# A hybrid S5 / dilated / forgetting attention block in fp32: the u stage in halves, four-operation complex tables on GpSimd, a new order of the first part, and attention scores of two heads interleaved in both row halves

## The chip, the cores and the metric

One Trainium2 chip, 8 cores, one program run on all of them with different data. A time is the device time in microseconds (us) of the slowest core; the time of a kernel is the median of its runs. The profiled execution is one run with the hardware profiler on, shown for its slowest core, core 5.

## The reference

One block over 1024 tokens of width 1024, batch 1, all in fp32. Cut to what is computed:

```python
h = rms_norm(x, g_pre_mix)
u, qkv_dsa, qkv_fox, f_logit = split(h @ w_in, (256, 3*384, 3*384, 6))
# S5 mixer: 16 groups of 16 channels, 64 complex states each
h_t = abar * h_{t-1} + bbar @ u_t          # abar = exp(a * dt), per state
y = gelu(re(c @ h_t) + d_skip * u)
y_ssm = y * sigmoid(y @ w_glu + b_glu)
# dilated attention, 6 heads of 64: windows (128, 1), (512, 4), (2048, 16), joined by a softmax of their lse
# forgetting attention, 6 heads of 64, causal:
log_f = log_sigmoid(f_logit + b_f);  cum = cumsum(log_f)
p = softmax(q @ k.T / 8 + cum[query] - cum[key])
mixed = concat(rms_norm(y_ssm), rms_norm(y_dsa), rms_norm(y_fox)) * g_mix
x = x + rms_norm(mixed @ w_out) * g_post_mix
gate, up = split(rms_norm(x, g_pre_ffn) @ w_gate_up, 2)      # d_ff = 2816
x = x + rms_norm((silu(gate) * up) @ w_down) * g_post_ffn
```

## The kernel before, in words

**Work of a core.** Each core owns 128 of the 1024 query tokens and computes the whole block for them; keys, values and the states that lead up to its tokens are computed from `x_t`, x turned and shifted so that the own tokens are the last ones (`OWN`). Nothing is exchanged between cores. Every fp32 product is made of three: both operands are split into a high part (written by ScalarE as fp32r) and a low part (the rest, by VectorE or GpSimd), and `three` (L1474) issues high·high, high·low and low·high. The trace names a matmul by its lines L1477, L1478, L1479.

**The stages, in TensorE's order.**
1. The u stage (L1502 to L1530): `u = w_u · x` over 8 slices k of the contraction into banks 0 to 3 (n is one of two halves of the output rows, h one of two halves of the 1024 columns). ScalarE writes `op_hi` (high part of x) and `uh` (high part of the weight), VectorE `op_lo` and `ul`; ScalarE squares x and VectorE adds the squares into `rb`. `token_sums` (L1494) sums them over partitions in 8 matmuls of one column; from them come `rs`, the reciprocal root, and by two matmuls of ones with `diag` (L1559) the row `rb` of scales.
2. The queries of the dilated heads (24 matmuls into bank 7), the values of 6 token tiles (`dilated_values`, 24 matmuls each), and among them the S5 part: `ud` is u scaled by `rb`; `mb` and `mt` are products of the powers of abar (`pwb`) and of bbar, made by VectorE, and `two` is a copy from `mt`; transposes lead to `ut`, `mb`, `bbt`, `uot`, `uo`. The small matmuls of L1614 give the state inputs of the prefix, those of L1628 the inputs of the own tokens. VectorE turns them by the tables `e8` and `e1` (`turned_back`), scans, and turns back into `hs`.
3. Keys, scores and outputs. Heads go in 6 pairs: pairs 0 to 2 are dilated, pairs 3 to 5 forgetting. The keys of a pair fill 128 rows (two heads of 64) and come in two halves of columns, `keys(n, b)`: 24 matmuls, then VectorE copies them out (`key_evac`, tile `kf`), ScalarE writes `k_hi`, GpSimd `k_lo`. A unit u is one head of a pair. `scores(u)` (L1656) multiplies 64 rows of queries and keys into two banks, `SCORE_BANK`: 2 and 3 for all units but the last. VectorE's `row_max(u)` adds the bias `fb` and finds the maximum `nm`, ScalarE's `exp_row(u)` writes the probabilities `pr`, TensorE turns them (`transposed(u)`, banks 4 and 5), ScalarE and VectorE split them (`probs_high`, `probs_low`), `outputs(u)` multiplies by the values (bank 6), `out_copy` copies, `turned(u)` turns the result back into bank 7, and `head_out(u)` scales it into `ya`. Dilated units use 704 of 1024 columns, the others all.
4. In between: the queries and values of the forgetting heads, the forget gates (`cumulated`), and the gate of the S5 part (`sgl`, from bank 7).
5. `mixed(k)` (w_out over 8 slices), the split of its input (`mx_hi`, `mx_lo`), then the FFN: `gate_up` and `down` over 11 chunks, with weight panels that ScalarE (`panels_high`) and VectorE (`panels_low`, tile `split_a`) split. This tail is left as it is by the change but for bank numbers.

**What sets the order.** Nothing is scheduled by a program: each engine's order is written out by hand, for stages 3 and 4 as one loop over pairs on TensorE, ScalarE and VectorE each, with `if n == ...` for what comes once. Engines wait for counters by hand-written `wait_ge`. PSUM has 8 banks of 512 columns: scores 2 and 3, probabilities 4 and 5, outputs 6, keys 0 and 1, turned results, queries and the S5 gate 7.

**GpSimd** (from L1343): `coefficient`, `abar_powers`, `input_matrix` (bbar), `table(e8, ...)` for 64 columns, `table(e1, ...)` for the near 4, after the queries the far part of e1; then low parts of key weights (`kw_lo`), of keys and of half the slot weights (`slot_low`). A complex product takes 6 operations (`cmul`, and the body of `table`). VectorE writes the remaining 32 columns of `e8` in six operations after `mb`'s matmuls, ahead of `turned_back` of the prefix.

**SP's queue** (L428 to L518) issues all loads in order, each behind its wait: x and w_u, the weights, then `mix_row`, `xo` and the bias rows of the forgetting heads (`load_bias`), and from L494 the panels.

## Time and profile before

| | |
|---|---|
| Time, median of 3 runs | 376.31 us (375.39 to 377.78) |
| Profiled execution | 375.67 us, span of its slowest core 373.9 us |
| Spans of the 8 cores | 370.7 to 373.9 us, granted clock 0.926 to 0.948 |
| TensorE matmul (PE) busy | 349.0 us, 93% |
| Weight loads (PEld) | 301.7 us, 81% |
| VectorE (DVE) | 265.7 us, 71% |
| ScalarE (ACT) | 196.4 us, 53% |
| GpSimd (POOL) | 109.3 us, 29% |
| DMA | 60.98 MB, mean 163 GB/s |

The span runs from the first to the last instruction of a core; the time has 1.8 us more around it. Busy shares are means over stages with different limits. The granted clock is what TensorE's throttle granted, as a share of 2.4 GHz. A wait is idle time of an engine, put down to what ended it.

### The profile page before, as it was taken

The page shows a single profiled execution, that of the slowest core. Times are in us where ns is not written, and L with a number is a line of the kernel's source. Part 1 is how long each engine was busy: PE and PEld are TensorE (multiplying, and loading weights), DVE is VectorE, ACT ScalarE, POOL GpSimd, SP SyncE. Part 2 cuts the span into 40 slices and gives each one's busy share as a digit, 9 for nine tenths or more (in the row PEclk, how much of TensorE's full clock was granted, in tenths as well). Part 3 has the DMA queues.
Part 4 walks back from the last instruction along what each step waited for, and adds up shares of the span by engine and source line. Part 5 has one row for each costly group of instructions (what it writes and reads, how often), then busy time and mean ns, then how long its engine had stood idle before and what let it go on. Part 6 is the DMA issues. An engine that isn't in the chain of part 4 may idle for free.

```text
span 373.9 us, 5086 instructions; the slowest of 8 cores (370.7 to 373.9 us)
## 1 busy us (share of the span) xinstructions
PE 349.0 (93%) x1878; PEld 301.7 (81%) x1878; DVE 265.7 (71%) x376; ACT 196.4 (53%) x320; POOL 109.3 (29%) x148
## 2 busy tenths in 40 slices
PE   6699779999979999999999999997999999999993
PEld 5478679999859979878999987785788888888882
DVE  3698896999998448754411135778999877777873
ACT  4887636312025744544311134778897666666642
POOL 5899999990258301354000010000000000000000
PEclk9989998999999799999999999999888888888999
DMA  5996300004312501661100199388999999998001
GB/s 91 297 316 229 113 3 0 2 2 151 134 41 73 168 0 20 209 226 58 57 2 0 32 306 344 114 251 263 305 353 331 351 309 329 336 349 301 3 1 56
DMA packets 18989, 60.98 MB, mean 163 GB/s; under 512 B 2312, under 2 KB 4616, under 8 KB 18964
## 3 DMA queue, kind: packets, MB, share of 16 engines
q1 hardware_dynamic: 18964, 60.66, 50.3%
q8 instruction: 15, 0.25, 0.3%
q14 instruction: 10, 0.08, 0.1%
HBM read 60.10 MB, written 0.55 MB: 162 GB/s over the span
## 4 chain that ended last, share of the span: by engine, by line
PE 72%; DVE 19%; issue 3%; DMA 3%; ACT 2%; SPq 1%; DVEq 0%; ACTq 0%
PE ps L1477 21%; PE ps L1478 20%; PE ps L1479 20%; DVE tm L858 4%; DMA xt<-x_t 3%; PE ps L1701 2%; PE ps L1688 2%; DVE zz L1010 2%; DVE hs L858 2%; DVE zz L858 1%; DVE slot_lo L858 1%; DVE e L858 1%; ACT slot_hi L679 1%; PE ps L1876 1%; DVE mb L858 1%
## 5 line engine op out<-in xcount | busy, mean ns | idle before, releaser
L1477 PE MATMUL ps<-slot_hi,op_hi 128*128 128x384 f32 (+1 forms) x120 | 41.9, 349 | 0.0
L1326 POOL TENSOR_TENSOR k_lo<-kf,k_hi 128x512 fp32r<-128x512 f32 (+2 forms) x11 | 16.8, 1530 | 85.4 <-ACT k_hi L604 85.4
L1478 PE MATMUL ps<-slot_lo,op_hi 128*128 128x384 f32 (+1 forms) x120 | 41.1, 342 | 0.0
L1479 PE MATMUL ps<-slot_hi,op_lo 128*128 128x384 f32 (+1 forms) x120 | 40.8, 340 | 0.0
L1477 PE MATMUL ps<-op_hi,kw_hi 128*128 128x512 f32 (+2 forms) x96 | 36.4, 379 | 1.8 <-DVE kf L858 1.7
L1478 PE MATMUL ps<-op_lo,kw_hi 128*128 128x512 f32 (+2 forms) x96 | 35.2, 366 | 0.0
L1479 PE MATMUL ps<-op_hi,kw_lo 128*128 128x512 f32 (+2 forms) x96 | 35.2, 366 | 0.0
L969 DVE SCALAR_TENSOR_TENSOR vs<-ps,rn,vs 128x384 fp32r<-128x384 f32 x14 | 8.6, 617 | 28.3 <-ACT vs L580 28.0
L604 ACT ACTIVATE k_hi<-kf 128x512 fp32r<-128x512 f32 (+2 forms) x12 | 6.7, 561 | 36.0 <-DVE kf L858 36.0
L858 DVE TENSOR_TENSOR split_a<-panel_raw,split_a 128x1024 fp32r<-128x1024 f32 x21 | 24.9, 1217 | 1.0 <-ACT split_a L703 1.0
L1477 PEld LDWEIGHTS ps<-slot_hi,op_hi 128*128 128x128 f32 x120 | 22.9, 191 | 0.3 <-issue 0.2
L1478 PEld LDWEIGHTS ps<-slot_lo,op_hi 128*128 128x128 f32 x120 | 23.0, 191 | 0.0
L1479 PEld LDWEIGHTS ps<-slot_hi,op_lo 128*128 128x128 f32 x120 | 22.9, 190 | 0.0
L1477 PEld LDWEIGHTS ps<-op_hi,kw_hi 128*128 128x128 f32 x96 | 18.9, 197 | 4.6 <-issue 1.9
L580 ACT ACTIVATE vs<-ps,rn 128x384 fp32r<-128x384 f32 x14 | 8.1, 579 | 26.7 <-PE ps L1479 26.7
L703 ACT ACTIVATE split_a<-panel_raw 128x1024 fp32r<-128x1024 f32 x21 | 21.4, 1053 | 0.0
L1479 PEld LDWEIGHTS ps<-op_hi,kw_lo 128*128 128x128 f32 x96 | 18.8, 196 | 2.5
L1478 PEld LDWEIGHTS ps<-op_lo,kw_hi 128*128 128x128 f32 x96 | 18.9, 197 | 2.1
L831 ACT ACTIVATE hid_hi_t<-ps 128x256 fp32r<-128x256 f32 x11 | 4.2, 385 | 30.0 <-PE ps L1876 30.0
L858 DVE TENSOR_TENSOR pt<-ps,pt 128x512 fp32r<-128x512 f32 (+1 forms) x24 | 14.3, 619 | 8.0 <-ACT pt L664 7.8
L1477 PE MATMUL ps<-split_a,h_hi 128*128 128x512 f32 x44 | 19.0, 432 | 0.0
L1479 PE MATMUL ps<-split_a,h_lo 128*128 128x512 f32 x44 | 18.9, 430 | 0.0
(343 smaller groups left out, 1004.7 us busy)
## 6 DMA issues: line engine op xcount, KB each, us to landing
panel_raw<-w_panels SPq DMA_DIRECT2D x30, 512.0 KB, 9.4
more<-w_panels SPq DMA_DIRECT2D x14, 512.0 KB, 12.1
raw_d<-w_panels SPq DMA_DIRECT2D x14, 512.0 KB, 12.0
xt<-x_t SPq DMA_DIRECT2D x7, 512.0 KB, 12.1
raw_m<-w_panels SPq DMA_DIRECT2D x7, 512.0 KB, 11.2
kw_raw<-w_k SPq DMA_DIRECT2D x6, 512.0 KB, 4.2
fb<-cum_scratch SPq DMA_DIRECT2D x6, 512.0 KB, 6.7
raw_h<-w_panels SPq DMA_DIRECT2D x5, 512.0 KB, 12.2
```

The lines of the kernel that those rows point to most:

```text
L580: act.activation(vs[:, m, :, 0:DH], ps[:, bank, 0:ATT_W].rearrange("p (h d) -> p h d", d=DH), ACT.Copy, scale=rn[:, m:m + 1]).then_inc(v_h ...
L604: act.activation(k_hi[:, n % 2, cols], kf[:, 0:cols.stop - cols.start], ACT.Copy).then_inc(k_high, 1)
L703: act.activation(panel(i)[0], raw(i), ACT.Copy).then_inc(panel_high, 1)
L858: return dve.tensor_tensor(out, a, b, op)
L969: dve.scalar_tensor_tensor(out=vs[:, m, :, DH:2 * DH], in0=ps[:, bank, 0:ATT_W].rearrange("p (h d) -> p h d", d=DH), scalar=rn[:, m:m + 1] ...
L1010: return dve.tensor_tensor_scan(out=row, data0=decay[:].rearrange("p j c -> p (j c)"), data1=row, initial=0.0, op0=ALU.mult, op1=ALU.add)
L1326: return pool.tensor_tensor(out, a, b, op)
L1477: pe.matmul(out, w_hi, x_hi, start=first, stop=False)
L1478: pe.matmul(out, w_hi, x_lo, start=False, stop=False)
L1479: return pe.matmul(out, w_lo, x_hi, start=False, stop=last)
L1688: last = pe.transpose(ps[:, 4 + b, tok(m % 4)], pr[:, tok(m)], ident[:])
L1701: last = pe.matmul(ps[:, 6, 0:2 * P], vs[:, m, u % NH, :], pt[:, m].rearrange("p a n -> p (a n)"), start=m == seen_tiles(u, 0).start, stop ...
```

## The change

**The u stage.** x and its splits come in halves for k = 0 and 1. u's parts are split ahead of x's. TensorE's matmuls of a slice go by kind (uh·op_hi for all sides, then ul·op_hi, then uh·op_lo), each kind behind a wait for what it reads; six matmuls of `ident` follow k = 0, and all 8 token sums stand ahead of the last two matmuls.

**Behind it.** All 24 query matmuls come before `diag`'s, the first values in two parts; VectorE makes `ud` ahead of `mb` and `mt`; ScalarE writes the first half of `slot_hi` ahead of the logarithm of `rs`.

**GpSimd.** `times` makes a complex product in four operations on both parts at once. `e8` is written for all 96 columns on GpSimd, and VectorE's six operations go. The temporary `far_tmp` shares memory with `bbt`, so ScalarE's copy of `bbt` waits for the new counter `e1_near`.

**Attention.** Units 0 to 3 keep `scores(u)`; pairs 2 to 5 use `pair_scores(n)`, which interleaves the matmuls of both units, one in rows 0 to 63, one in rows 64 to 127; the odd unit writes banks 0 and 1. Keys from (3, 1) on all go to bank 7, `turned` to bank 4 (behind the reading of the next unit's probabilities), `mixed` to banks 7 and 3. The loop over pairs is written out on all three engines in a new order. `keys(1, 1)` comes ahead of `scores(0)`; the biases are computed behind `row_max(4)`; SP loads two bias rows ahead of `mix_row` and `xo`; VectorE splits panel 5 ahead of `mx_lo` for k = 5. The diff, cut:

```diff
@@ input_parts
-            return [half(0), half(1)] if k == 0 else [slice(0, SEQ)]
+            return [half(0), half(1)] if k < 2 else [slice(0, SEQ)]
-        SCORE_BANK = [2] * (UNITS - 1) + [0]
-        VF_BANK = [(0, 1, 7)[m % 3] for m in range(NT)]
+        SCORE_BANK = [0 if u % 2 and u >= 2 * PAIRED else 2 for u in range(UNITS)]
+        VF_BANK = [(2, 3, 0)[m % 3] for m in range(NT)]
+        QT_BANK = (7, 3)
+        Z_BANK = (7, 3)
...
         def key_psum(n, b):
-            return ps[:, b if n else 7 - b, key_bank(n, b)]
+            if n == 0:
+                return ps[:, 7 - b, key_bank(n, b)]
+            return ps[:, b if (n, b) < (PAIRED + 1, 1) else 7, key_bank(n, b)]
...
@@ block.sync
-            sync.dma_start(mix_row[:], gain_rows[0].partition_broadcast(P)).then_inc(mix_in, 16)
-            sync.dma_start(xo[:], x_own).then_inc(tail_rows_in, 16)
             load_bias(1)
             sync.wait_ge(max_done, NH)
             load_bias(0)
+            sync.dma_start(mix_row[:], gain_rows[0].partition_broadcast(P)).then_inc(mix_in, 16)
+            sync.dma_start(xo[:], x_own).then_inc(tail_rows_in, 16)
...
@@ block.scalar
             act.wait_ge(s5_pe, S5_PE["bbt_mm"] + 1)
+            act.wait_ge(s5_pool, S5_POOL["e1_near"] + 1)
             act.activation(bbt[:].rearrange("p r n s -> p (r n) s"), quarters(7), ACT.Copy).then_inc(s5_act, 1)
...
@@ block.vector
-            dve.wait_ge(s5_pe, S5_PE["mb_mm"] + 4)
-            rest = NC - ST
-            w_re, w_im = (wp[:, r, 9, :].unsqueeze(2).to_broadcast((P, NJ, rest)) for r in range(2))
-            tt(e8[:, 0, :, ST:NC], e8[:, 0, :, 0:rest], w_re, ALU.mult)
...
+            key_evac(3, 0)
+            probs_low(3)
+            norm_mean(dve, link, SSM, SSM_W)
+            cumulated()
+            row_max(4)
+            biases()
+            head_out(2)
+            row_max(5)
+            probs_low(4)
+            key_evac(3, 1)
...
+            panels_low(5, 6)
             for k in range(5, KT):
                 mixed_low(k - 3, slice(k, k + 1), ps[:, MIX_BANK[k - 5], 0:P].unsqueeze(1))
-                if k == 5:
-                    panels_low(5, 6)
...
@@ block.gpsimd
+            def times(out, a, b_re, b_im, t):
+
+                tt(out, a, b_re, ALU.mult)
+                link(tt(t, a, b_im, ALU.mult))
+                tt(out[:, 0], out[:, 0], t[:, 1], ALU.subtract)
+                link(tt(out[:, 1], out[:, 1], t[:, 0], ALU.add))
...
-            table(e8, 3, ST)
+            table(e8, 3, NC)
             pool.sem_inc(s5_pool, 1)
             near = TS // 2
             table(e1, 1, near)
+            pool.sem_inc(s5_pool, 1)
...
@@ block.tensor
+            for k in range(KT):
+                for sides in ([0], [1]) if k < 2 else (range(2),):
+                    pe.wait_ge(uf_high, u_part(k) + 1)
+                    pe.wait_ge(x_high, inputs_by(k, sides[-1]))
+                    projected(uh, op_hi, k, sides, first=k == 0)
+                    pe.wait_ge(uf_split, u_part(k) + 1)
+                    projected(ul, op_hi, k, sides)
+                    pe.wait_ge(x_split, inputs_by(k, sides[-1]))
+                    if k == KT - 1:
+                        projected(uh, op_lo, k, [0], last=True)
+                        token_sums()
+                        projected(uh, op_lo, k, [1], last=True).then_inc(u_mm, 1)
+                    else:
+                        projected(uh, op_lo, k, sides)
+                if k == 0:
+                    keep_busy(6)
...
+            def pair_scores(n):
+
+                pe.wait_ge(q_split, n // 3 + 1)
+                pe.wait_ge(exp_done, 2 * n)
...
+                for b in range(2):
+                    pe.wait_ge(k_low, 2 * n + b + 1)
...
+                    for i, (q_part, k_part) in enumerate(((q_hi, k_hi), (q_hi, k_lo), (q_lo, k_hi))):
+                        for s in range(2):
+                            last = pe.matmul(out[s], q_part[rows_[s], n % 3, :], k_part[rows_[s], n % 2, cols], start=i == 0,
+                                             stop=i == 2 and not causal)
...
+                last.then_inc(qk_done, 2)
...
             def transposed(u):
...
+                if u >= 2:
+                    pe.wait_ge(y_done, u - 1)
...
             def turned(u):
                 pe.wait_ge(ot_done, u + 1)
+                pe.wait_ge(pt_low, 2 * min(u + 2, UNITS))
...
+            pair_scores(4)
+            keys(5, 0, range(KT // 2, KT))
+            turned(6)
+            outputs(7)
+            transposed(8)
+            keys(5, 1, range(KT // 2))
+            turned(7)
+            keys(5, 1, range(KT // 2, KT))
+            outputs(8)
...
+            transposed(9)
+
+            pair_scores(5)
+            turned(8)
+            outputs(9)
+            transposed(10)
+            pe.transpose(ps[:, 2, 0:P], ya[:, tok(2)], ident[:]).then_inc(mix_mm, 1)
+            pe.wait_ge(mix_split, 1)
             mixed([0])
```

**Three places of the new order.** First TensorE in the u stage, from the second half of k = 0 into k = 1. Before (`op_hi`, `op_lo` are the parts of x, `uh`, `ul` of the weight; a row stands for one matmul unless it has a count):

```order
L1510 MATMUL ps<-op_hi,ul 128x512 [waits uf_split]
L1510 MATMUL ps<-op_hi,ul 128x512
L1513 MATMUL ps<-op_lo,uh 128x512 [waits x_split]
L1513 MATMUL ps<-op_lo,uh 128x512
L1477 MATMUL ps<-op_hi,uh 128x512 [waits x_split,uf_split]
L1478 MATMUL ps<-op_lo,uh 128x512
L1479 MATMUL ps<-op_hi,ul 128x512
L1477 MATMUL ps<-op_hi,uh 128x512
L1478 MATMUL ps<-op_lo,uh 128x512
```

And now:

```order
L1537 MATMUL ps<-op_lo,uh 128x512 [waits x_split]
L1537 MATMUL ps<-op_lo,uh 128x512
L1516 MATMUL ps<-ident 128x128 x6
L1537 MATMUL ps<-op_hi,uh 128x512 [waits x_high,uf_high]
L1537 MATMUL ps<-op_hi,uh 128x512
L1537 MATMUL ps<-op_hi,ul 128x512 [waits uf_split]
L1537 MATMUL ps<-op_hi,ul 128x512
L1537 MATMUL ps<-op_lo,uh 128x512 [waits x_split]
L1537 MATMUL ps<-op_lo,uh 128x512
```

A slice's three products of one side stood together behind waits for all parts; now the products with the high part come first and each kind has its own wait, with the `ident` matmuls between the slices.

Then VectorE behind the low parts of the value weights (`slot_lo`), where `ud` is what TensorE's transposes read. Before:

```order
L858 TENSOR_TENSOR slot_lo<-slot_raw,slot_hi 128x1560 [waits w_high] x2
L858 TENSOR_TENSOR mb<-pwb,bbar 128x1024 [waits s5_pool]
L858 TENSOR_TENSOR mb<-pwb,bbar 128x1024
L858 TENSOR_TENSOR mt<-mb 128x1024 [waits dve_chain]
L858 TENSOR_TENSOR ud<-ps,rb 128x2x320 [waits u_mm,sq_done,rb_done,dve_chain]
L858 TENSOR_TENSOR ud<-ps,rb 128x384
L858 TENSOR_TENSOR ud<-ps,rb 128x2x320
L858 TENSOR_TENSOR ud<-ps,rb 128x384
L858 TENSOR_TENSOR mb<-pwb,bbar 128x1024 x2
L858 TENSOR_TENSOR mt<-mb 128x1024 [waits dve_chain]
L985 COPY two<-mt 128x512 [waits dve_chain]
```

And now:

```order
L895 TENSOR_TENSOR slot_lo<-slot_raw,slot_hi 128x1560 [waits w_high] x2
L895 TENSOR_TENSOR ud<-ps,rb 128x2x320 [waits sq_done,u_mm,rb_done]
L895 TENSOR_TENSOR ud<-ps,rb 128x384
L895 TENSOR_TENSOR ud<-ps,rb 128x2x320
L895 TENSOR_TENSOR ud<-ps,rb 128x384
L895 TENSOR_TENSOR mb<-pwb,bbar 128x1024 [waits s5_pool]
L895 TENSOR_TENSOR mb<-pwb,bbar 128x1024
L895 TENSOR_TENSOR mt<-mb 128x1024 [waits dve_chain]
L895 TENSOR_TENSOR mb<-pwb,bbar 128x1024 [waits dve_chain]
L895 TENSOR_TENSOR mb<-pwb,bbar 128x1024
L895 TENSOR_TENSOR mt<-mb 128x1024 [waits dve_chain]
L1022 COPY two<-mt 128x512 [waits dve_chain]
```

The four operations of `ud` moved ahead of two `mb` products and one `mt`; nothing else changed place here.

Last TensorE at the scores of forgetting units: unit 6 of pair 3 before (`k_hi`, `q_hi` and the low parts, `mask_b` the causal mask), then the first matmuls of the keys that follow:

```order
L1477 MATMUL ps<-k_hi,q_hi 128x512 [waits k_low,exp_done,q_split]
L1478 MATMUL ps<-k_lo,q_hi 128x512
L1479 MATMUL ps<-k_hi,q_lo 128x512
L1477 MATMUL ps<-k_hi,q_hi 128x512 [waits k_low]
L1478 MATMUL ps<-k_lo,q_hi 128x512
L1479 MATMUL ps<-k_hi,q_lo 128x512
L1675 MATMUL ps<-mask_b,ident_b 128x128 x2
L1477 MATMUL ps<-op_hi,kw_hi 128x512 [waits k_evac]
L1478 MATMUL ps<-op_lo,kw_hi 128x512
L1479 MATMUL ps<-op_hi,kw_lo 128x512
```

And now the pair scores of pair 3, for units 6 and 7 together:

```order
L1706 MATMUL ps<-k_hi,q_hi 128x512 [waits k_low,exp_done,q_split]
L1706 MATMUL ps<-k_hi,q_hi 128x512
L1706 MATMUL ps<-k_lo,q_hi 128x512 x2
L1706 MATMUL ps<-k_hi,q_lo 128x512 x2
L1706 MATMUL ps<-k_hi,q_hi 128x512 [waits k_low]
L1706 MATMUL ps<-k_hi,q_hi 128x512
L1706 MATMUL ps<-k_lo,q_hi 128x512 x2
L1706 MATMUL ps<-k_hi,q_lo 128x512 x2
L1711 MATMUL ps<-mask_b,ident_b 128x128 x4
L1509 MATMUL ps<-op_hi,kw_hi 128x512 [waits kw_split]
L1510 MATMUL ps<-op_lo,kw_hi 128x512
L1511 MATMUL ps<-op_hi,kw_lo 128x512
```

Each product stands twice in a row, once for each unit, and one wait for the exponential of the unit before serves both units.

## Rows read from the trace of the kernel before

**Rows 1.** The page, part 2: TensorE's granted clock in 40 slices, tenths.

```profile
PEclk9989998999999799999999999999888888888999
```

**Rows 2.** Busy time by stage: window, busy us and count per engine, clock, DMA.

```profile
core 5: us, PE busy (x) PEld busy (x) DVE busy (x) ACT busy (x) POOL busy (x), PEclk, DMA share, GB/s
...
39.00:54.00 15.00, 10.96 (x56) 9.36 (x56) 14.71 (x17) 9.19 (x16) 14.61 (x17) 1.00 0.21 71
...
142.60:177.30 34.70, 34.03 (x185) 28.39 (x182) 21.91 (x33) 15.83 (x32) 13.41 (x7) 1.00 0.42 138
...
211.40:248.10 36.70, 35.83 (x213) 29.52 (x212) 20.88 (x39) 19.83 (x35) 1.28 (x1) 1.00 0.73 237
```

**Rows 3.** Waits of TensorE: us in total, times, longest us.

```profile
PE ps L1477 <- DVE ul L858: 2.6, 1, 2.6
PE ps L1477 <- DVE split_a L858: 2.2, 2, 1.7
PE ps L1571 <- DVE ud L858: 2.1, 1, 2.1
PE ps L1559 <- DVE diag L858: 1.9, 1, 1.9
PE ps L1477 <- DVE kf L858: 1.7, 1, 1.7
...
PE ps L1719 <- DVE sgl L858: 0.6, 1, 0.6
PE ps L1477 <- DVE q_lo L976: 0.6, 1, 0.6
```

**Rows 4.** Timeline of TensorE, u stage: start, us, engine, line, operation, idle before.

```profile
15.98 0.50 PE L1477 MATMUL ps<-op_hi,uh 128*128 128x512 f32 x1 [2.59 <-DVE ul L858]
...
18.40 0.63 PE L1479 MATMUL ps<-op_hi,ul 128*128 128x512 f32 x1
...
35.81 0.72 PE L1499 MATMUL ps<-ones_f,rb 128*128 128x1 f32 x6
```

**Rows 5.** Timeline of VectorE, end of the u stage.

```profile
33.04 1.23 DVE L858 TENSOR_TENSOR rb<-rb,sq 128x1024 f32<-128x1024 f32 x1
...
39.09 0.17 DVE L932 TENSOR_SCALAR rs<-ps 128x8 f32<-128x8 f32 x1 [3.12 <-PE ps L1499]
```

**Rows 6.** Timeline of VectorE, 46 to 72 us.

```profile
46.85 2.76 DVE L858 TENSOR_TENSOR mb<-pwb,bbar 128x1024 f32<-128x1024 f32 x2
...
51.05 2.48 DVE L858 TENSOR_TENSOR ud<-ps,rb 128x640 f32<-128x640 f32 x4
...
58.95 0.56 DVE L976 SCALAR_TENSOR_TENSOR q_lo<-ps,q_hi 128x384 fp32r<-128x384 f32 x1
...
65.50 0.47 DVE L858 TENSOR_TENSOR e<-e,wp 128x256 f32<-128x256 f32 x1 [0.86 <-PE ps L1593]
...
71.31 1.82 DVE L858 TENSOR_TENSOR tm<-ps,e 128x768 f32<-128x768 f32 x2
```

**Rows 7.** Timeline of GpSimd and of VectorE where they overlap.

```profile
105.74 3.37 POOL L1326 TENSOR_TENSOR kw_lo<-kw_raw,kw_hi 128x1024 fp32r<-128x1024 f32 x1
...
106.89 3.30 DVE L858 TENSOR_TENSOR hs<-tm 128x1024 f32<-128x1024 f32 x1
```

**Rows 8.** Timeline of TensorE, the two groups of small state matmuls.

```profile
68.33 2.86 PE L1614 MATMUL ps<-ut,mb 128*64 128x96 f32 x64
...
77.77 1.43 PE L1628 MATMUL ps<-uo,bbt 32*64 32x128 f32 x64
```

**Rows 9.** Timeline of TensorE, first score matmul of unit 8 and what follows.

```profile
218.73 0.50 PE L1477 MATMUL ps<-k_hi,q_hi 64*128 64x512 f32 x1
...
220.42 0.48 PE L1477 MATMUL ps<-op_hi,kw_hi 128*128 128x512 f32 x1
```

**Rows 10.** Timeline of VectorE and ScalarE: row maximum and exponential of unit 10.

```profile
235.56 1.23 DVE L1087 CUSTOM_DVE_ANT_0 ps<-ps,fb 128x1024 f32<-128x1024 f32 x1 [1.86 <-PE ps L1675]
...
236.88 1.11 ACT L655 ACTIVATE pr<-ps,nm 128x1024 f32<-128x1024 f32 x1 [1.46 <-DVE nm L1087]
```

605 lines of the change are left out of this document (295 added, 310 removed).

## The prediction, on record before the changed kernel was run

> **What bounds the kernel now.** I read the page first: TensorE is busy in nearly every slice, and its granted clock is 7 to 9 tenths in a few slices near the start, near the middle and over most of the tail [rows 1]. So a gain must come from TensorE's stalls, from low clock, or from fewer TensorE cycles. Then the busy time by stage [rows 2]: between 39 and 54 us TensorE works 10.96 of 15.00 us while VectorE works 14.71, so there VectorE leads. Between 142.6 and 177.3 (pairs 2 and 3) TensorE works 34.03 of 34.70 us, and 35.83 of 36.70 between 211.4 and 248.1 (pairs 4 and 5): there only fewer cycles help, until VectorE and ScalarE, near 22 us in each, hold it up. The tail, from about 263 us on, runs at 8 tenths and is untouched by the change. Last the list of waits of TensorE [rows 3]: 2.6 us for ul in the u stage, 1.9 for diag, 2.1 for ud, 1.7 for a key evacuation, 2.2 for weight panels. These and their places are what the change can move.
>
> **Term A, the u stage.** Before, TensorE waits until 15.98 us for ul of k=1, since ScalarE and VectorE treat u's second part after x, and the matmuls behind it take 0.63 us each instead of about 0.40 (1.2 instead of 2.4 GHz) for a while [rows 4]; it then runs behind to the end. VectorE's last addition of squares begins at 33.04 and takes 1.23, so it ends at 34.3; the token sums that follow it end when rs starts, at 39.09 [rows 5]. In the changed order u's part comes first, k=1 comes in halves, and matmuls that need only the high part go first, so TensorE starts k=1 near 13.5. ScalarE and VectorE have the same work from k=2 on, so the squares still end at 34.3, and the 8 sums (16 records; a row of 6 takes 0.6 from its start to the next matmul) add 1.6: 35.9 at best, a gain of 3.1. If the clock falls as before, about 1 us of backlog is left. I take 2.2, with bounds 0.5 and 3.1. The six added ident matmuls lie in time when TensorE has nothing to do; uncovered they would cost some 1.3 us.
>
> **Term B, from the sums to the own state.** Call T the end of the sums (39.05 before). Before, diag is waited for (1.9) between the two halves of the queries, and ud (2.1), because VectorE makes two mb products and mt (46.85 to 51.05, 4.2 us) before ud [rows 3, 6]. Now all queries stand ahead of diag and ud ahead of mb: slot_lo ends 7.9 behind T, ud 2.5 later at T+10.4, and TensorE (24 query matmuls, diag, 24 value matmuls) comes to it at T+10.5. Both stalls go. What is late next is the product table: the same VectorE work now ends with q_lo at about T+20.5 (59.5 before, also T+20.5), and TensorE is there at T+19, so 1.5 us come back. Behind that, the 6 table operations of VectorE (65.50 to 71.31, 5.8 us, [rows 6]) go to GpSimd. They stood beside TensorE's matmuls of L1614, which ended at 71.2 [rows 8]: VectorE then waits for TensorE, and the gain is what TensorE has gained, 4.0 - 1.5 = 2.5, plus about 0.9 of matmuls that ran at half clock behind the ud stall: 3.4. From here VectorE's chain leads to the key evacuation at 111.18 unchanged, and TensorE's wait of 1.7 there gets longer by whatever the move of keys(1,1) ahead of scores(0) saves; that move is worth nothing.
>
> Against it stands a new wait: ScalarE's bbt copy waits for GpSimd's near table, with the mb copies queued behind it, for which TensorE's state matmuls wait. GpSimd now has 28 table operations for 96 columns where it had 42 for 64, but of up to 512 elements. The trace shows what an overlap costs: an hs subtraction of VectorE took 3.30 us beside a kw_lo of GpSimd of 3.37 [rows 7], the same form 1.23 otherwise. Counting one GpSimd operation for each VectorE operation in the dense stretch, the near table is done between T+20 and T+23.5; the copy wants it at T+21. I take 3.0 for term B, with bounds 0.5 and 3.5.
>
> The Trainium skill (SBUF — State Buffer, Terms) says that VectorE and GpSimd share one port pair, held for a whole instruction, and that the loser is fully blocked. By that rule fewer, longer GpSimd operations block VectorE for longer each, about 1.1 us instead of 0.5, which would take up to 1 us off term B; the hs row agrees with the rule.
>
> **Term C.** turned(0) no longer shares a bank with the gate of the first mixer, so its wait of 0.6 us for sgl goes [rows 3]. +0.6 (0 to 0.6).
>
> **Term D, scores in pairs.** A unit's scores with masks take 218.73 to 220.42, 1.69 us [rows 9]. They use 64 of 128 rows. Interleaved, the two units' matmuls stand in different row halves and banks. Whether they overlap: 64 records of 128 columns in quarters of rows took 1.43 us (L1628), 64 records of 96 columns over all rows 2.86 (L1614) [rows 8], that is 0.17 against 0.47 ns a column and record. So row groups do overlap here, 2.7 times with four of them, and I take full overlap with two: a pair takes 1.78 instead of 3.38 and saves 1.6 in pairs 3 to 5; pair 2 (704 of 1024 columns) saves 1.1. Sum 5.9; bounds 0 and 5.9.
>
> The Trainium skill (TensorE: Matmul & The Clock Gate, Part 3) gives 3.07 times for four row tiles; with that in place of 2.7 the sum stays the same. It also says that loads of weights overlap only between row groups, which would favour the pair.
>
> Most of this is not kept, as VectorE and ScalarE work on the two units one behind the other. A row maximum takes 1.23 + 0.14 and an exponential 1.12 + 0.19 [rows 10]. I wrote out the new order with those rows:
> - Pairs 2 and 3: 2.7 saved, and the old 0.6 for q_lo. transposed(4) waits about 0.9 for exp(4), because VectorE's cumulated stands ahead of row_max(4); keys(4,1) waits about 0.7, since all keys from (4,0) on share bank 7 and VectorE does slot_low, head_out(4) and row_max(7) ahead of the evacuation. Kept: 1.8.
> - Pairs 4 and 5: 3.2 saved. transposed(10) waits 1.3 for exp(10), mixed([0]) 0.7 for its panel, mixed([1]) and mixed([2]) some 0.5: the chain of row maxima, exponentials, probability copies and panel splits sets the end. Kept: 1.0.
> Term D is 2.8, with bounds -2 (no overlap and the new stalls) and 5.9.
>
> **Term E.** VectorE now splits panel 5 while it waits for mx_hi; before, TensorE waited 1.7 (of the 2.2 in [rows 3]) for that. One split is 1.2 us: +0.9 (0 to 1.2).
>
> **Sum.** 2.2 + 3.0 + 0.6 + 2.8 + 0.9 = 9.5 us. The profiled execution took 375.67 with a span of 373.9; its span would be 364.4 and its time 366.2. The median of the runs shown is 376.31, 0.6 above it, so the sum leans no further than that. Behind the attention part everything keeps its distance: the first panels are asked for when the last fox value is done and the others when the last key is evacuated, and both points move with TensorE.
>
> **Rivals.**
> 1. The pairs don't overlap: term D is 0 to -2. For it: all matmuls of the scores stream 512 columns, those of L1628 only 128. Against: [rows 8]. Time 366.2 + 2.8 + 1 = 370.0.
> 2. The near table is late and holds bbt: term B falls to 0.5. For it: [rows 7] and the longer GpSimd operations. Against: fewer operations, begun some 7 us earlier since the powers and bbar shrink too. Time 366.2 + 2.5 = 368.7.
> 3. Slower: the shared bank 4. turned(u) now waits until the probabilities of u+1 are read, and transposed(u) until head_out(u-2) has read the same bank. If VectorE reaches head_out only behind both row maxima, a key evacuation and a split (1.37 + 1.37 + 0.7 + 1.2 = 4.6 us) and no key block (2.9 us) stands between, each of 8 units costs 1.7, some 14 us in all. It decides from 1.7 us a unit, and makes 366.2 + 14 = 380. Against: in the new order a key half stands ahead of almost every turned and transposed.
> 4. The low clock of the tail (8 tenths in [rows 1]) begins earlier, as TensorE is denser. 40 us of attention work at that clock take 40 x 0.2/0.8 = 10 us more: 376.2. Against: between 142.6 and 177.3 TensorE is busy for 98% at a granted clock of 1.00.
> The Trainium skill (TensorE: Matmul & The Clock Gate, Part 1) has a peak-current limit that lowers a whole die to 13/16 under dense matmuls on three cores; by it rival 4 would follow; the clock of the tail agrees, that of pairs 2 and 3 does not.
>
> **How the numbers follow.** The forecast 0.67, rival 1 0.12, rival 2 0.13, rival 4 0.05, rival 3 0.03. The time is the forecast's, 366.2. All bounds at their good end give 375.7 - 14.3 = 361.4, and saved half-clock stretches could add a microsecond: low end 360.5. The high end takes in rivals 1 and 2: 371.5. A measurement tells about 1% from no change, 3.8 us. Faster by over 1% hold the forecast, rivals 1 and 2 nearly whole and a part of rival 4: 0.91. Within 1%: 0.06. Slower: 0.03.
>
> **What would show it.** In the changed profile: rs starts near 37 (A); no wait for diag and ud, a wait of 1 to 2 us before the transposes of two, the first zz product of the prefix states about 5 us earlier than 73, and bbt not waiting for GpSimd (B); the score matmuls of a pair in about 1.8 us (D), with waits of about 1 us at the transposes of units 4 and 10; VectorE's panel split between ya and mx_lo (E). A pair in over 3 us means rival 1, a long wait of ScalarE before bbt rival 2, waits for head_out in each pair rival 3. The prediction is wrong if the attention part keeps more than 2 us fewer or more than stated, or if the tail changes.

## The result, and the profile after

The changed kernel took 373.95 us, median of 5 runs (373.19 to 374.41), beside 376.4 for the kernel before in 5 runs; the ratio is 0.992, with an interval of 0.989 to 0.995. It is faster, by 0.8% and not by the 2.7% that was forecast: 373.95 lies above the range of 360.5 to 371.5. The profiled execution took 373.19 us.

The page of the changed kernel (span and part 2) answers to [rows 1]:

```profile
span 371.4 us, 5079 instructions; the slowest of 8 cores (365.2 to 371.4 us)
...
PEclk9999997999998699999999999999988888888999
```

The tail is as before. The first thing to see is in the spans of the cores. Before they lay between 370.7 and 373.9 us, now they spread over 6 us, and the time is that of the slowest:

```profile
core 1: 365.2 us, clock 0.945
...
core 5: 371.4 us, clock 0.936
```

Core 1 is 7.7 us shorter than in the run before (372.9), core 5, the slowest, only 2.5. So the gain must be looked for core by core. For that I read five moments from VectorE's and ScalarE's timelines of all 8 cores: the start of rs (end of the token sums), the first product of the prefix states (tm), the first row maximum (unit 0), the stretch from the row maximum of unit 3 to the first copy of the forgetting values (pairs 2 and 3), and that from the last copy of a value to the last ya (pairs 4 and 5). Medians of the 8 cores, in brackets the largest, in us:

| kernel | rs | product behind rs | row max 0 behind rs | pairs 2, 3 | pairs 4, 5 |
|---|---|---|---|---|---|
| before | 38.9 (40.8) | 31.2 | 71.7 | 44.3 (44.4) | 36.9 (36.9) |
| changed | 35.5 (37.8) | 33.9 | 73.2 | 42.4 (42.7) | 35.7 (37.9) |
| changed, second group (e5_after_again) | 35.3 (37.6) | 34.0 | 73.4 | 43.5 (44.4) | 38.1 (39.3) |
| e1_old_tables | 35.5 (39.6) | 28.4 | 73.1 | 42.4 (43.5) | 36.8 (40.1) |
| e2_fill_wait | 35.8 (39.7) | 33.2 | 72.7 | 42.4 (43.4) | 36.5 (40.0) |
| e3_values_first | 35.9 (39.3) | 33.9 | 73.1 | 42.4 (43.4) | 36.6 (39.6) |
| e4_unpaired | 35.3 (36.6) | 34.0 | 73.5 | 44.0 (44.1) | 37.9 (37.9) |
| e6_last_table_vector | 35.3 (37.0) | 29.9 | 70.1 | 42.4 (46.0) | 35.5 (38.0) |
| e7_bias_first | 35.3 (38.8) | 34.2 | 73.5 | 42.4 (43.6) | 35.4 (35.5) |
| e8_all_three | 35.5 (36.7) | 30.6 | 70.7 | 42.4 (45.5) | 35.4 (35.5) |
| e9_u_stage_alone | 35.1 (37.0) | 29.7 | 73.8 | 44.3 (44.3) | 36.9 (36.9) |
| e10_bias_first_unpaired | 35.4 (37.3) | 34.5 | 73.7 | 44.0 (44.1) | 37.9 (37.9) |
| e11_bias_swapped | 35.3 (36.8) | 30.2 | 70.3 | 42.4 (42.4) | 35.4 (35.4) |
| e12_swapped_filled | 34.7 (37.0) | 30.1 | 70.5 | 42.3 (42.4) | 35.4 (35.4) |

The second line against the first: 3.4 us gained in the u stage, 1.5 lost again up to the first row maximum, 1.9 gained in pairs 2 and 3 on nearly every core, and in pairs 4 and 5 1.5 gained on four cores, 0.9 on core 5 and up to 1.0 lost on three. Core 5, the slowest, has 1.3 from the u stage, but reaches the first row maximum only 0.2 earlier (110.84 for 111.02) and that of unit 3 0.45 later (137.93 for 137.48). It gains 1.9 in pairs 2 and 3, 0.9 in pairs 4 and 5 and 0.3 from there to the first hid, and loses 0.3 in the tail: 2.5 in all, with the roundings.

TensorE's waits, core 5 (us in total, times, longest), answer to [rows 3]:

```profile
PE ps L1620 <- DVE q_lo L1003: 3.8, 1, 3.8
...
PE ps L1509 <- DVE kf L895: 2.8, 2, 2.3
PE ps L1537 <- ACT op_hi L565: 2.8, 3, 1.8
PE ps L1919 <- DVE xu L1319: 1.8, 2, 1.4
...
PE ps L1747 <- DVE ya L1129: 0.8, 2, 0.4
PE ps L1509 <- DVE mx_lo L895: 0.6, 1, 0.6
```

The waits for ul, diag, ud and sgl are gone, as was meant. In their place stands one for q_lo of 3.8, and the key evacuation is waited for longer. In the u stage core 5 now waits 2.8 us for op_hi, in three times, where it was 0.9; core 1 waits 0.2. The stages of core 5, columns as in [rows 2]:

```profile
39.00:54.00 15.00, 14.88 (x87) 12.84 (x86) 14.83 (x15) 9.52 (x22) 14.61 (x12) 1.00 0.21 72
54.00:71.30 17.30, 13.47 (x120) 12.97 (x120) 9.59 (x10) 6.29 (x14) 16.41 (x23) 0.80 0.00 1
```

Between 54 and 71.3 us TensorE now works 13.47 of 17.30 us, at a clock of 0.80; before it was busy for all of it on this core, at 0.90. Why is seen in the timelines of core 5, whose columns are start, duration, engine, line and operation, with idle time before it and what ended it in brackets. TensorE first, then VectorE with ScalarE's copy of bbt at the end, then GpSimd:

```profile
60.98 1.09 PE L1620 MATMUL ps<-ident,two 128*128 128x128 f32 x4 [3.83 <-DVE q_lo L1003]
61.86 3.62 PE L1625 MATMUL ps<-ident,mt 128*128 128x128 f32 x16
```

```profile
37.82 0.17 DVE L969 TENSOR_SCALAR rs<-ps 128x8 f32<-128x8 f32 x1 [0.59 <-PE ps L1530]
...
48.87 3.19 DVE L895 TENSOR_TENSOR mb<-pwb,bbar 128x1024 f32<-128x1024 f32 x2
52.09 1.96 DVE L895 TENSOR_TENSOR mt<-mb 128x1024 f32<-128x1024 f32 x1
54.08 3.63 DVE L895 TENSOR_TENSOR mb<-pwb,bbar 128x1024 f32<-128x1024 f32 x2
57.75 1.63 DVE L895 TENSOR_TENSOR mt<-mb 128x1024 f32<-128x1024 f32 x1
...
60.29 0.55 DVE L1003 SCALAR_TENSOR_TENSOR q_lo<-ps,q_hi 128x384 fp32r<-128x384 f32 x1
...
63.40 0.60 ACT L651 ACTIVATE bbt<-ps 128x512 f32<-128x512 f32 x1 [5.47 <-POOLq L1453]
```

```profile
47.42 1.05 POOL L1371 TENSOR_TENSOR far_tmp<-e,wp 128x512 f32<-128x512 f32 x1
...
51.05 1.92 POOL L1371 TENSOR_TENSOR e<-e,wp 128x512 f32<-128x512 f32 x1
52.93 2.02 POOL L1371 TENSOR_TENSOR far_tmp<-e,wp 128x512 f32<-128x512 f32 x1
...
61.00 2.25 POOL L1371 TENSOR_TENSOR e<-e,far_tmp 128x16 f32<-128x16 f32 x2
```

rs starts at 37.82. VectorE's two groups of mb and mt take 3.19 + 1.96 + 3.63 + 1.63 = 10.4 us. Before, the first group took 4.2 (46.85 to 51.05, [rows 6]) and the second some 4.4, 8.6 in all, beside GpSimd operations of at most 192 elements instead of 512. Then q_lo starts 22.5 us behind rs, where it was 19.9 behind. TensorE has been idle for 3.8 us, and the 16 transposes of mt behind that take 3.62 us at a granted clock of 0.50; before they took 1.91 at 1.00. And ScalarE's copy of bbt has waited 5.47 us for GpSimd's queue (POOLq), whose near table ends only then, with the last row above. In the kernel before that table ended no earlier, at 63.96 on core 5, but nothing waited for it: the copy of bbt began at 63.88.

The pair scores of units 6 and 7, the first product and what follows, answer to [rows 9]:

```profile
162.32 0.50 PE L1706 MATMUL ps<-k_hi,q_hi 64*128 64x512 f32 x2
...
164.13 0.48 PE L1509 MATMUL ps<-op_hi,kw_hi 128*128 128x512 f32 x1
```

A pair takes 1.81 us, where one unit took 1.69. Last VectorE's row maximum of unit 10, in the timeline of core 2 and then in that of core 1:

```profile
230.40 1.23 DVE L1114 CUSTOM_DVE_ANT_0 ps<-ps,fb 128x1024 f32<-128x1024 f32 x1 [1.41 <-DMA fb<-cum_scratch]
```

```profile
227.82 1.23 DVE L1114 CUSTOM_DVE_ANT_0 ps<-ps,fb 128x1024 f32<-128x1024 f32 x1 [0.26 <-PE ps L1711]
```

and, from the operations on fb of core 2, the time from issue to landing of its six DMAs, in the kernel before and then in the changed one:

```profile
DMA to landing us min/median/max: 3.7/8.3/11.8
```

```profile
DMA to landing us min/median/max: 4.1/7.1/15.2
```

On core 2 the row maximum waits 1.41 us for the DMA of its bias row, on core 1 for the scores. Cores 0, 2, 5 and 6 have such a wait in the changed kernel, cores 2 and 6 one ahead of unit 6 too; no core has one before. These four are the ones of 368.7 us and more.

### The profile page after: what moved, and what is told of

The parts are those of the page before. It is cut to its first block, busy times and chain, and to the rows that moved or that the text cites. A ratio compares the mean times of both kernels' runs of the same rounds, so it can differ in the third digit from the quotient of the medians.

```text
span 371.4 us, 5079 instructions; the slowest of 8 cores (365.2 to 371.4 us)
## 1 busy us (share of the span) xinstructions
PE 346.1 (93%) x1890; PEld 299.5 (81%) x1890; DVE 261.4 (70%) x371; ACT 196.6 (53%) x321; POOL 104.2 (28%) x122
## 4 chain that ended last, share of the span: by engine, by line
PE 64%; DVE 18%; DMA 8%; issue 4%; ACT 3%; SPq 2%; DVEq 0%; ACTq 0%
PE ps L1509 18%; PE ps L1510 17%; PE ps L1511 17%; DMA fb<-cum_scratch 4%; DMA xt<-x_t 4%; PE ps L1537 3%; DVE tm L895 2%; DVE mb L895 2%; PE ps L1747 1%; DVE hs L895 1%; DVE zz L1047 1%; DVE slot_lo L895 1%; DVE mt L895 1%; PE ps L1625 1%; PE ps L1760 1%
## 5 line engine op out<-in xcount | busy, mean ns | idle before, releaser
L1510 PE MATMUL ps<-op_lo,kw_hi 128*128 128x512 f32 (+2 forms) x96 | 35.8, 372 | 0.0
L996 DVE SCALAR_TENSOR_TENSOR vs<-ps,rn,vs 128x384 fp32r<-128x384 f32 x14 | 8.6, 616 | 24.3 <-ACT vs L600 24.0
L1510 PEld LDWEIGHTS ps<-slot_lo,op_hi 128*128 128x128 f32 x120 | 22.8, 190 | 0.0
L1371 POOL TENSOR_TENSOR e<-e,far_tmp 128x8 f32<-128x8 f32 (+5 forms) x18 | 20.4, 1155 | 0.7
```

The source lines that it names most:

```text
L996: dve.scalar_tensor_tensor(out=vs[:, m, :, DH:2 * DH], in0=ps[:, bank, 0:ATT_W].rearrange("p (h d) -> p h d", d=DH), scalar=rn[:, m:m + 1] ...
L1371: return pool.tensor_tensor(out, a, b, op)
L1510: pe.matmul(out, w_hi, x_lo, start=False, stop=False)
```

## The experiments

Twelve kernels in three groups of four, each group on one chip and with its own runs of the kernel before, which took 367.9, 368.3 and 374.5 us. The groups differ in the tail: in the first two the stretch from the first hid to zo takes 83.9 us at a granted clock of 1.00, in the third, as in the result above, 90 to 94 us with long stretches of 0.81. So ratios are compared, and stretches of the table. Only the second group has a run of the changed kernel itself. Its ratio there is 0.998 (e5_after_again), above the 0.992 of the result, and the two intervals do not meet; so what an edit of the other groups does to the time is uncertain by as much, and the stretches carry the argument.

**e1_old_tables.** GpSimd's and VectorE's table code of the kernel before in the changed kernel: six operations for a product, 64 columns of e8 on GpSimd and 32 on VectorE, and no wait of ScalarE ahead of bbt.

```diff
-            act.wait_ge(s5_pool, S5_POOL["e1_near"] + 1)
...
-            def times(out, a, b_re, b_im, t):
+            def cmul(o_re, o_im, a_re, a_im, b_re, b_im, t1, t2):
...
-            table(e8, 3, NC)
+            table(e8, 3, ST)
```

> The changed kernel with the tables of the kernel before: six operations a complex product on GpSimd, e8 for 64 columns, the last 32 columns by six operations of VectorE, no wait for e1_near. Theory 1 (the wide table operations of GpSimd stretch VectorE's mb and mt, and TensorE waits for that): mb, mt and two take 9.1 us in all instead of 10.8 to 11.6, q_lo starts 20.5 us behind rs instead of 22.4, TensorE's wait ahead of the transposes of two falls from 3.8 to 4.5 us to about 2.5, the first prefix product starts 1 to 2 us earlier, and the time is 372 to 373. Rival (the tables cost nothing, the delay comes from the move of ud): q_lo stays 22.4 us behind rs, and with VectorE's six operations back the time is the changed kernel's or up to 1 us more, 374 to 375.

Measured: 366.91 us, ratio 0.997 (0.994 to 0.999). VectorE's timeline of core 5:

```profile
34.97 0.17 DVE L968 TENSOR_SCALAR rs<-ps 128x8 f32<-128x8 f32 x1 [0.36 <-PE ps L1553]
...
44.92 2.48 DVE L894 TENSOR_TENSOR mb<-pwb,bbar 128x1024 f32<-128x1024 f32 x2
47.44 1.23 DVE L894 TENSOR_TENSOR mt<-mb 128x1024 f32<-128x1024 f32 x1
48.70 2.65 DVE L894 TENSOR_TENSOR mb<-pwb,bbar 128x1024 f32<-128x1024 f32 x2
51.38 1.31 DVE L894 TENSOR_TENSOR mt<-mb 128x1024 f32<-128x1024 f32 x1
...
53.69 0.54 DVE L1002 SCALAR_TENSOR_TENSOR q_lo<-ps,q_hi 128x384 fp32r<-128x384 f32 x1
...
63.36 1.82 DVE L894 TENSOR_TENSOR tm<-ps,e 128x768 f32<-128x768 f32 x2
...
83.44 2.36 DVE L894 TENSOR_TENSOR tm<-ps,e 128x1024 f32<-128x1024 f32 x2 [0.66 <-POOLq L1497]
```

mb and mt now take 2.48 + 1.23 + 2.65 + 1.31 = 7.7 us, q_lo starts 18.7 us behind rs and the product 28.4, all as theory 1 has it and further: in the median the product is 5.5 us earlier. The move of ud, which e1 keeps, is not what delays q_lo. Yet the first row maximum is where it was, 73.1. The last row says why: VectorE waits for GpSimd, whose second table is now late. To see how late, take the last operation of that table on GpSimd, core 5, in the kernel before, in the changed one, in this one and in e9_u_stage_alone (below):

```profile
82.69 0.67 POOL L1326 TENSOR_TENSOR e<-e,turn_tmp 128x224 f32<-128x224 f32 x1
```

```profile
78.42 0.66 POOL L1371 TENSOR_TENSOR e<-e,turn_tmp 128x224 f32<-128x224 f32 x1
```

```profile
82.68 0.67 POOL L1380 TENSOR_TENSOR e<-e,turn_tmp 128x224 f32<-128x224 f32 x1
```

```profile
83.26 0.67 POOL L1333 TENSOR_TENSOR e<-e,turn_tmp 128x224 f32<-128x224 f32 x1
```

and VectorE's first product with it (tm of 1024 elements), in the kernel before, the changed one and e9_u_stage_alone:

```profile
86.03 2.34 DVE L858 TENSOR_TENSOR tm<-ps,e 128x1024 f32<-128x1024 f32 x2
```

```profile
85.73 2.35 DVE L895 TENSOR_TENSOR tm<-ps,e 128x1024 f32<-128x1024 f32 x2
```

```profile
84.01 2.36 DVE L865 TENSOR_TENSOR tm<-ps,e 128x1024 f32<-128x1024 f32 x2 [0.48 <-POOLq L1449]
```

Before, in e1 and in e9 GpSimd ends at the same time, 83.3 to 83.9, however early the sums ended: it works without a break for all this stretch. In e1 and e9 VectorE starts 0.75 us behind the start of that last operation, that is, as soon as it can, on seven and on six of the 8 cores; before on none (2.3 us or more). From this product to the third key evacuation (kf) it is 24.3 to 24.5 us in all four. So this product sets the first row maximum, and two lists lead to it: GpSimd's tables, and what VectorE and TensorE do. The changed kernel shortened the first (78.42) and lengthened the second; e1 has the second short and the first as long as before. Neither theory had that.

**e2_fill_wait** and **e3_values_first.** In front of TensorE's wait for mt and q_lo, e2 has 16 ident matmuls and e3 the first half of the values of token tile 2, which stood behind the transposes of ud:

```diff
             dilated_values(1, range(KT // 2, KT))
+            keep_busy(16, 5)
```

```diff
             dilated_values(1, range(KT // 2, KT))
+            dilated_values(2, range(KT // 2))
...
-            dilated_values(2, range(KT // 2))
```

> The changed kernel with 16 matmuls of ident into bank 5 in front of TensorE's wait for mt and q_lo, so that TensorE works through the stall of 3.8 to 4.5 us without doing anything useful. Theory 1 (what the stall costs beyond itself is the half clock behind it: 3.3 to 3.6 us for the 16 transposes of mt that took 1.9 before): those transposes take 1.9 us again, the first prefix product starts about 2 us earlier, and the time falls by 1.5 to 2, to about 372. Rival (the low clock comes by itself, wherever it falls): the transposes stay at 3.3 us on most cores, or a stretch of low clock moves to the next stage, and the time stays at 374.

> The changed kernel with the first half of the values of tile 2 (12 matmuls, 2.4 us) moved from behind the transposes of ud to the front of the wait for mt and q_lo. Theory 1: TensorE's wait there falls from 3.8 to 4.5 us to 1.5 to 2, the transposes of mt run at full clock (1.9 us), but TensorE then waits about 1 us for the copy of uot; the first prefix product starts 2.5 to 3 us earlier, and as VectorE's chain leads from there on, the time falls by 2 to 3, to about 371.5. Rival (VectorE's chain up to the keys is bound by something else, as its own contention with GpSimd): the product starts earlier but the first row maximum does not, and the time stays at 374.

Measured: 366.76 us, ratio 0.997 (0.995 to 0.998), and 367.27, ratio 1.000 (0.998 to 1.001). TensorE in e2_fill_wait, core 3, then in e3_values_first, core 0:

```profile
59.18 0.63 PE L1621 MATMUL ps<-ident,two 128*128 128x128 f32 x4 [0.79 <-DVE q_lo L1003]
59.65 1.91 PE L1626 MATMUL ps<-ident,mt 128*128 128x128 f32 x16
62.74 0.66 PE L1632 MATMUL ps<-ident,ud 128*128 128x128 f32 x4 [1.19 <-ACT bbt L651]
```

```profile
59.05 1.09 PE L1621 MATMUL ps<-ident,two 128*128 128x128 f32 x4 [2.21 <-DVE q_lo L1003]
...
65.12 0.66 PE L1639 MATMUL ps<-ident,uot 128*128 128x128 f32 x4 [1.62 <-ACT uot L659]
```

With the stall filled the transposes of mt run in 1.91 us: the low clock behind them does come from the idle time. But TensorE then waits 1.19 us for bbt, and the product is 0.7 us earlier, not 2. In e3 the wait for q_lo is 2.21 us, and 1.62 go into a wait for uot, copied behind bbt and mb; the product does not move. Both failed in the same way: the chain to the product runs over GpSimd's near table, bbt and mb, and TensorE's stall is only its shadow. In e3 the transposes of mt still took 3.13 us on core 0; on core 3 they took 1.91, as expected, and the product was no earlier there either. This is rival 2 of the prediction. No run gave `far_tmp` memory of its own, so what the wait alone costs, without the longer operations, stays open.

**e4_unpaired.** The two units of a pair one behind the other, same banks and order:

```diff
-                    for i, (q_part, k_part) in enumerate(((q_hi, k_hi), (q_hi, k_lo), (q_lo, k_hi))):
-                        for s in range(2):
-                            last = pe.matmul(out[s], q_part[rows_[s], n % 3, :], k_part[rows_[s], n % 2, cols], start=i == 0,
-                                             stop=i == 2 and not causal)
+                for s in range(2):
+                    rows_ = slice(DH * s, DH * (s + 1))
+                    for b in range(2):
+                        last = three(ps[:, SCORE_BANK[2 * n + s] + b, key_bank(n, b)], q_hi[rows_, n % 3, :], q_lo[rows_, n % 3, :],
+                                     k_hi[rows_, n % 2, cols], k_lo[rows_, n % 2, cols], True, not causal)
```

> The changed kernel with the matmuls of pairs 2 to 5 one unit behind the other, not interleaved; everything else, order and banks too, as in the changed kernel. Theory 1 (interleaved matmuls of two row halves overlap fully, and most of the gain is given back to VectorE and ScalarE): a pair of forgetting units takes 3.4 us instead of 1.8, the stretch from the row maximum of unit 3 to the values of the forgetting heads takes 44 to 45 us instead of 42.4, that from the end of the values to the last ya 36 to 37 instead of 35.4, and the time is 2 to 4 us longer, 376 to 378. Rival (the waits behind the scores absorb it, as the exponentials lead): less than 1 us longer, 374 to 375.

Measured: 366.92 us, ratio 0.998 (0.995 to 1.000). The stretches are 44.0 us (44 to 45 expected) and 37.9 (36 to 37 expected), together 4.1 more than on the undisturbed cores of the changed kernel. The edit also reports each unit as soon as it is ready, where the pair was reported once, so 4.1 is what pairing is worth in this order, with that included. The time was to be 2 to 4 us longer than the changed kernel's. Its ratio is that of e5_after_again, and 0.5%, 2 us, above that of the result. All eight cores now have 37.9, where in e1 to e3 some have 35.4 and the slowest 39.6 to 40.1. So on the core that sets the time at least half of what pairing gains is lost.

**e5_after_again, e6_last_table_vector, e7_bias_first, e8_all_three.** e5 is the changed kernel itself. In e6 GpSimd makes e8 without its last 32 columns, and VectorE makes these in four operations, ahead of its wait for the first product:

```diff
-            table(e8, 3, NC)
+            table(e8, 3, ST)
...
+            tt(e8[:, :, :, ST:NC], e8[:, :, :, 0:rest], w_re, ALU.mult)
+            link(tt(hs[:, :, :, 0:rest], e8[:, :, :, 0:rest], w_im, ALU.mult))
+            tt(e8[:, 0, :, ST:NC], e8[:, 0, :, ST:NC], hs[:, 1, :, 0:rest], ALU.subtract)
+            link(tt(e8[:, 1, :, ST:NC], e8[:, 1, :, ST:NC], hs[:, 0, :, 0:rest], ALU.add))
```

In e7 SP's queue takes the bias rows of units 4 and 5 behind four weight panels instead of behind ten:

```diff
-            for i in range(10):
+            for i in range(4):
                 sync.dma_start(raw(i), w_panels[i]).then_inc(arrival(i), 16)
...
+            for i in range(4, 10):
+                sync.dma_start(raw(i), w_panels[i]).then_inc(arrival(i), 16)
```

e8 has both, and five ident matmuls behind outputs(9), ahead of the transposes of unit 10.

> The changed kernel as it is, beside the edits of this group. All theories: on a chip whose tail runs at full clock the kernel before takes 368; the changed kernel is 1 us faster, 366.5 to 367.5, with the spans of its cores between 359 and 366. Theory 2 (the spread comes from the bias rows of units 6 and 10, whose DMAs stand behind panels): exactly the cores whose VectorE waits for a DMA into fb have a span above 362, the others 359 to 361; the kernel before has no such wait on any core.

> The changed kernel, but GpSimd's table e8 ends at 64 columns, and VectorE makes the last 32 by four operations (of 512 and 256 elements) in the 8 us in which it waits for the small state matmuls. Theory 1, as mended by the first group (ScalarE's copy of bbt waits 5.5 to 7.8 us for GpSimd's near table, and TensorE's state matmuls for what follows that copy): GpSimd's near table ends about 6 us earlier, the wait of bbt goes, the transposes of two start 1 us earlier, the first prefix product starts 3 to 5 us earlier, about 30 us behind rs instead of 34, and since GpSimd's far table also ends earlier (it was late with the old tables) the first row maximum comes 2 to 4 us earlier than in the changed kernel. A gain of 2 to 3.5 us on the undisturbed cores; on the slowest core it shows only in part as long as theory 2's wait remains: 364 to 366. Rival: VectorE's chain from the first product on fills with GpSimd's operations, so that the first row maximum stays within 1 us, and the time too.

> The changed kernel with the loads of the bias rows of units 10 and 11 issued behind the first 4 weight panels instead of behind 10. Theory 2: VectorE's wait for fb ahead of the row maximum of unit 10 goes on every core, TensorE's wait for the exponential of unit 10 is 1.1 us everywhere, the stretch of half clock from 234 to 242 us goes, the stretch from the end of the forgetting values to the last ya is 35.5 us on all 8 cores instead of 35.4 to 39, and as the slowest core sets the time, it falls by 2 to 4 us, to 363 to 365. Rival (the half clock comes from something else, as the wait for the exponential itself): cores with a stretch of 37 us and more remain, and the time changes by less than 1 us.

> Both edits (the last table product on VectorE, the bias rows behind 4 panels) and 5 matmuls of ident ahead of the transposes of unit 10, in TensorE's wait for the exponential. If theories 1 and 2 both hold and add, the gains are 2 to 3.5 and 2 to 4 us on the slowest core: 360 to 363. If they share the same slack, as the bias rows are late by the clock of DMA and not by that of VectorE, the sum is smaller: 362 to 364.

Measured: 368.25 us, ratio 0.998 (0.996 to 1.001); 363.23, ratio 0.986 (0.983 to 0.989); 364.71, ratio 0.990 (0.987 to 0.992); 361.37, ratio 0.981 (0.979 to 0.984).

e5: in this group the changed kernel gains nothing that can be told. The time missed the 366.5 to 367.5 expected. Seven of eight cores wait for the bias row of unit 10; the one that doesn't, core 1, has the shortest span, 358.9. Of the seven, core 2 has 361.5, below the 362 expected of a core that waits. Why more cores wait here than in the first profile is not shown.

e6, the timelines of ScalarE and VectorE on core 1:

```profile
58.01 0.60 ACT L651 ACTIVATE bbt<-ps 128x512 f32<-128x512 f32 x1 [3.39 <-POOLq L1460]
```

```profile
59.40 0.80 DVE L895 TENSOR_TENSOR e<-e,wp 128x512 f32<-128x512 f32 x1
60.12 1.33 DVE L895 TENSOR_TENSOR hs<-e,wp 128x512 f32<-128x512 f32 x1
61.49 1.93 DVE L895 TENSOR_TENSOR e<-e,hs 128x256 f32<-128x256 f32 x2
65.06 1.82 DVE L895 TENSOR_TENSOR tm<-ps,e 128x768 f32<-128x768 f32 x2 [1.64 <-PE ps L1653]
```

bbt still waits 3.39 us for GpSimd here, but its copy starts 22.8 us behind rs, where on core 5 of the changed kernel it was 25.6. VectorE's four operations fit in the time in which it waits for TensorE anyway (1.64 us are left of it). The product comes 29.9 behind rs instead of 34.0 and, since GpSimd's far table ends earlier too, the first row maximum 70.1 instead of 73.4. The gain of 5 us on the slowest core is more than the 2 to 4 expected. The wait of bbt is shorter and not gone, the edit leaves the wait for `e1_near` where it is, and on this core mb and mt still take 9.7 us. So the length of GpSimd's list ahead of the near table is shown to delay the product for the greater part, and the stretched mb and mt for the smaller.

e7, VectorE has the bias row in time. TensorE's stages from 205 to 245 us on core 6, in e5_after_again and in e7_bias_first:

```profile
205.00:245.00 40.00, 37.10 (x219) 32.03 (x217) 19.14 (x36) 18.43 (x33) 1.29 (x1) 0.91 0.62 200
```

```profile
205.00:245.00 40.00, 37.85 (x239) 32.41 (x238) 21.35 (x39) 20.39 (x36) 1.29 (x1) 1.00 0.64 211
```

The clock is 0.91 in the first and 1.00 in the second, and pairs 4 and 5 take 35.4 us on all eight cores. The rival falls: the wait for the exponential stays (1.1 us on each core), and no core has low clock there. One wait for the row of unit 6 is left, on cores 0 and 5 (43.6 and 43.0 in pairs 2 and 3). Unit 10's row shows the cause: on core 2 of the changed kernel it takes 15.2 us from issue to landing behind ten panels, here 5.8 behind four.

e8: 361.37, inside the first of the two ranges; 5.0 and 3.5 us alone, 6.9 together, so they add for the greater part (e8 has the ident matmuls besides).

**e9_u_stage_alone, e10_bias_first_unpaired, e11_bias_swapped, e12_swapped_filled.** e9 is the kernel before with the new u stage and nothing else of the change; e10 is e7 with e4's edit; e11 is e6 and e7 together, and each bias row goes to the other half of fb, so that the first row is loaded without a wait:

```diff
-                sync.dma_start(fb[:, i % 2, :], cum_dram[i].partition_broadcast(P)).then_inc(fb_in[i % 2], 16)
+                sync.dma_start(fb[:, (i + 1) % 2, :], cum_dram[i].partition_broadcast(P)).then_inc(fb_in[i % 2], 16)
-            load_bias(1)
-            sync.wait_ge(max_done, NH)
-            load_bias(0)
+            load_bias(0)
+            sync.wait_ge(max_done, NH)
+            load_bias(1)
```

The row maximum reads the other half in the same way. e12 adds e8's five ident matmuls.

> The kernel before with the new u stage alone (halves for k = 0 and 1, u's parts first, matmuls by kind, all token sums in one go, the six ident matmuls). Theory 1 (behind rs, VectorE and GpSimd work the same list as before, and each waits while the other works): rs starts at 35.5 in the median of the cores instead of 38.9 and 37 to 39 on the slowest instead of 40.8, but GpSimd's tables do not start earlier, so that the first row maximum, 71.7 us behind rs before, comes 73 us behind rs: a gain of 2 of the 3.4 us. The time falls by 1 to 2.5 us, to 366 to 367. Rival (the u stage's gain is kept in full, and the loss is due to the other edits of the first part): 71.7 behind rs, the time falls by 3 to 3.5, to 365.

> The changed kernel with the bias rows of units 10 and 11 behind 4 panels, as in e7_bias_first, and the matmuls of pairs 2 to 5 not interleaved. With the bias rows out of the way this shows what the interleaving is worth. From e4_unpaired: 44.0 us instead of 42.4 from the row maximum of unit 3 to the forgetting values, 37.9 instead of 35.4 from their end to the last ya, so 4.1 us more than e7_bias_first's 364.7: 368 to 369. Rival (the row maxima and exponentials would set the end anyway): under 2 us more.

> The last table product on VectorE, the bias rows of units 10 and 11 behind 4 panels, and the two buffers of the bias rows exchanged, so that unit 6's row lies in the half that is free early and is loaded first, and unit 7's waits for the dilated row maxima instead. Without the ident matmuls ahead of the transposes of unit 10. Theory 2: VectorE's wait for a DMA ahead of the row maximum of unit 6 (4 to 6 us on one to six cores of each run above, where the stretch from the row maximum of unit 3 to the forgetting values took 43 to 46 us instead of 42.4) goes, the stretch is 42.4 us on all cores, the slowest core comes to within 2 us of the median, and the time is 360 to 361.5. Rival (unit 7's row is now as late): 361.5 to 363.

> As e11_bias_swapped, with 5 matmuls of ident ahead of the transposes of unit 10. In e7_bias_first and e8_all_three the stretch to the last ya is 35.4 us with them and without; only a stretch of half clock at 253 to 261 us is rarer with them. Same time as e11_bias_swapped within 0.5 us, 360 to 361.5.

Measured: 372.59 us, ratio 0.997 (0.994 to 0.999); 374.36, ratio 1.000 (0.998 to 1.002); 366.32, ratio 0.980 (0.977 to 0.983); 366.43, ratio 0.979 (0.977 to 0.982).

The times expected for these four were worked out from the second group, where the kernel before took 368; here it took 374.5, so only differences can be compared. e9 is 1.9 us faster than the kernel before, and 1 to 2.5 were expected by theory 1.

e9: rs starts 3.8 us earlier, but the first row maximum comes 73.8 behind it instead of 71.7, so 1.7 of the 3.8 are kept. The product of the rows above starts at 84.01, 0.75 behind the start of GpSimd's last table operation: as GpSimd's list ends where it ended before, over half of the gain of the u stage cannot pass.

e10 against e7, 1.000 against 0.990 in two groups: with the bias rows in time pairing is worth 1.0%, 3.7 us, close to the 4.1 of the stretches, and the rival's "under 2 us" falls.

e11 and e12: 8.1 and 8.0 us under the kernel before, the largest gains found; the 360 to 361.5 expected was 7 to 8 under the 368 of the second group. No core waits for a DMA ahead of a row maximum; pairs 2 and 3 take 42.4, pairs 4 and 5 35.4 on every core, and the spans lie between 361.8 and 363.8 in e11, 361.6 and 364.8 in e12. The rival (unit 7's row now late) falls, and the ident matmuls make no difference.

## Why the prediction was wrong

**The bound** was read rightly for each core, but the time is that of the slowest of eight, and I worked out one core.

**Term A** was right in its direction and too small: 3.4 us in the median, above its bound of 3.1, and 3.0 between the slowest (40.8 to 37.8), for a term of 2.2; core 5 has 1.3. The step "so the squares still end at 34.3" missed: their last addition ends between 32.6 and 32.9 on five cores, and at 35.5 on core 5, where TensorE waits for `op_hi`. By e9 less than half of it reaches the first row maximum when nothing else is changed, which term A did not say.

**Term B** failed, and it is what the sum broke on: 3.0 forecast, and 1.5 lost (73.2 instead of 71.7 behind rs). The first product of the prefix states was to come about 5 us earlier, and on core 5 it came 0.6 later (71.92 for 71.31). The failed steps, as the prediction put them: "the same VectorE work now ends with q_lo at about T+20.5": it started at T+22.5, and ended at T+23.0. And "the near table is done between T+20 and T+23.5; the copy wants it at T+21": the copy started at T+25.6 on core 5, and between T+23.6 and T+27.5 on the others. What was mis-sized is the price of the overlap, on both sides: GpSimd's operations of 512 elements took 1.92 and 2.02 us beside VectorE's mb and mt, and 1.05 beside ud. The mechanism had been written down as rival 2, whose 0.5 us kept were still too many. mb and mt took 1.8 us more (10.4 for 8.6) on core 5, and 7.7 in e1 beside the short operations. By the rule of the Trainium skill (SBUF — State Buffer, Terms), which has the two engines exclude each other for a whole instruction, the prediction set off up to 1 us against term B, and then left that out of its sum. The 2.0 us of that reckoning are nearer to what came than 3.0, and still too many.

The step "From here VectorE's chain leads to the key evacuation at 111.18 unchanged" left out that this chain also waits for GpSimd's second table, as e1 and e9 show. It cost the changed kernel nothing: it is clear of that wait, and from the first product to the first row maximum it takes 38.9 us on core 5, for 39.7 before. Its product with this table starts at 85.73 on core 5, for 86.03 before; e6, which shortens both lists, is 3.3 us earlier at the first row maximum.

**Term C** came in its step and not in its gain of 0.6: there is no wait for sgl, but two waits of 0.4 for ya took its place.

**Term D** was right in its mechanism (1.81 us a pair, 1.78 forecast), in pairs 2 and 3 (1.9 kept, 1.8 forecast) and on four cores in pairs 4 and 5 (1.5, for 1.0). In part that is luck: of the waits forecast, the 0.9 for exp(4) did not come (0.4 for ya did), and by e4 pairing itself is worth 1.6 in pairs 2 and 3, for 2.7 forecast. What the term missed is a transfer, and no step of the prediction followed SP's queue. Unit 10's bias row is issued behind ten weight panels in both kernels, and its row maximum is wanted 22.0 us behind the last copy of a value, where it was 24.1. From its own issue it is wanted no sooner, but the panels stand closer ahead. On core 2 the first panel is issued at 210.6 and the row at 221.2 before, at 207.3 and 215.1 now; the row takes 11.8 and 15.2 us to land, so it lands 22.4 and 23.1 us behind the first panel, and it was wanted 24.2 us behind it before. The wait costs up to 1.4 us and then more at a lower clock (0.82 to 0.92 between 228 and 236 us on cores 0, 2 and 6, 1.00 on the others): 37.5 to 37.9 us on these three cores, 36.0 on core 5. e7 shows it.

**Term E**: TensorE's wait fell from 1.7 to 0.6, but from the last ya to the first hid only 0.3 us are left (27.2 to 26.9): the first of the two waits for xu grew from 0.65 to 1.4. On core 5 that is ScalarE's doing, which the term did not look at: behind mx_hi it still splits five panels, and begins the sum of squares ahead of xu (L821) at 254.71, straight behind the last split, while VectorE idles 1.54 us for it. Before, it had 0.42 us to spare there.

**The rivals.** 1 (no overlap) falls by the 1.81 us. 2 came, and at a higher price. 3 (bank 4) falls: 0.8 us of waits for ya in all. 4 (low clock early) falls in pairs 2 and 3, where every core kept 1.00 between 134 and 177 us; lower clocks did come elsewhere, among others behind the waits for q_lo and for the bias row.

Summed for the median core: 3.4 - 1.5 + 1.9 + 1.2 + 0.3 = 5.3, less 0.8 between the row maxima of units 0 and 3 (25.3 to 26.1, where the key evacuation is waited for longer), gives 4.5; VectorE's last instruction ends 4.3 earlier (370.4 to 366.1), and medians of stretches add only roughly. On the slowest core it is 2.5, and that is the result.

## What to carry to other kernels

When an order gets denser, ask of each transfer that the moved work needs when it is issued and what stands ahead of it in its queue, on the slowest core and not on the one of the page. Where VectorE and GpSimd stretch each other, as here, count their work as one list: a stall removed on TensorE gives nothing if the list of both ends at the same time, and a table moved from one to the other pays only where the first has idle time to take it back. On eight cores an edit that helps four and hurts three can lose what it gains, so read the spread of every stretch.

## What was not expected of the hardware

- A GpSimd product of 512 elements took 1.05 us beside VectorE's ud, which reads PSUM, and 1.92 beside mb and mt, which do not; mt of 1024 elements took 1.96 beside it and 1.23 beside GpSimd operations of 128.
- Six DMAs of 512 KB took 3.7 to 11.8 us to land on core 2 before, and 4.1 to 15.2 in the changed kernel, the longest behind ten panels; cores with the same program differed by whether the row was there in time.
- The same tail ran at a granted clock of 1.00 in two groups of runs (83.9 us from hid to zo) and with long stretches of 0.81 in the others (92.3 in the median before), 8 us apart, and with it the time of the kernel before by 6 to 8 us. The groups ran on different chips; whether the chip decides it is not shown.
